# Sample attention on four column quarters, cache pages laid over 32 partitions

**Profiler page.** The page is one execution under the profiler, slowest core; times in us unless marked ns, Lnnn a source line. Parts: engine busy times, 40 slices in busy tenths (PEclk is TensorE's granted clock), DMA queues, the critical chain, the costliest instruction groups (busy, mean ns, idle before and its releaser), DMA issues. The chain is left out here.

```text
span 2082.5 us, 33259 instructions
## 1 busy us (share of the span) xinstructions
PE 1894.5 (91%) x12569; PEld 1587.9 (76%) x12569; DVE 1196.7 (57%) x2352; ACT 682.7 (33%) x1376; POOL 281.1 (13%) x317
## 2 busy tenths in 40 slices
PE   5999999986599977998999699999999999999997
PEld 5888899885278864666554287999899999999996
DVE  4275488999866647763333367455554454455546
ACT  5332257562623323553322144311121221211113
POOL 4324323211610002001133100000000000000000
PEclk9999999998699986999999799999999999999998
DMA  5224322111010006205998462211111111111102
GB/s 152 73 67 120 100 74 72 41 31 54 9 42 3 2 6 230 75 2 171 305 324 293 142 218 71 82 41 41 41 41 41 42 50 41 49 63 41 41 31 86
DMA packets 121979, 177.33 MB, mean 85 GB/s; under 512 B 33256, under 2 KB 73833, under 8 KB 121692
## 3 DMA queue, kind: packets, MB, share of 16 engines
q1 hardware_dynamic: 104476, 118.05, 17.7%
q0 software_dynamic: 17344, 57.16, 8.7%
HBM read 156.64 MB, written 18.01 MB: 84 GB/s over the span
## 5 line engine op out<-in xcount | busy, mean ns | idle before, releaser
L2602 PE MATMUL banks<-front_h_hi,front_w_hi 128*128 128x364 f32 (+2 forms) x744 | 258.0, 347 | 23.9 <-POOL front_w_lo L635 10.0
L2602 PE MATMUL banks<-h_hi,ml_up_hi 128*128 128x364 f32 (+1 forms) x768 | 253.6, 330 | 1.8 <-DVE h_lo L2793 1.8
L2604 PE MATMUL banks<-h_hi,ml_up_lo 128*128 128x364 f32 (+1 forms) x768 | 253.5, 330 | 0.0
L2603 PE MATMUL banks<-h_lo,ml_up_hi 128*128 128x364 f32 (+1 forms) x768 | 253.5, 330 | 0.0
L2603 PE MATMUL banks<-front_h_lo,front_w_hi 128*128 128x364 f32 (+2 forms) x744 | 250.1, 336 | 0.0
L2604 PE MATMUL banks<-front_h_hi,front_w_lo 128*128 128x364 f32 (+2 forms) x744 | 249.9, 336 | 0.0
L3030 DVE TENSOR_TENSOR x<-x,banks 128x512 f32<-128x512 f32 x256 | 175.8, 687 | 126.1 <-PE banks L2604 125.9
L2602 PE MATMUL banks<-ml_down_hi,ml_hid_hi 128*128 128x512 f32 x512 | 200.1, 391 | 2.5 <-DVE ml_hid_lo L3008 2.5
L2603 PE MATMUL banks<-ml_down_lo,ml_hid_hi 128*128 128x512 f32 x512 | 199.8, 390 | 0.0
L2604 PE MATMUL banks<-ml_down_hi,ml_hid_lo 128*128 128x512 f32 x512 | 199.8, 390 | 0.0
L299 DVE TENSOR_SCALAR_CACHE_REDUCE work<-arena,work 128x384 bf16<-128x384 f32 (+5 forms) x194 | 176.1, 957 | 1.0 <-issue 0.3
(11 more groups left out here) (457 smaller groups left out, 3419.5 us busy)
## 6 DMA issues: line engine op xcount, KB each, us to landing
upper<-in_cache_k SPq DMA_DIRECT2D x128, 256.0 KB, 4.2
upper<-in_cache_v POOLq DMA_DIRECT2D x112, 256.0 KB, 4.4
arena<-in_w_up SPq DMA_DIRECT2D x32, 512.0 KB, 4.1
arena<-in_w_down SPq DMA_DIRECT2D x32, 512.0 KB, 5.3
work<-in_w_in POOLq DMA_DIRECT2D x30, 512.0 KB, 4.6
op_raw<-in_w_out SPq DMA_DIRECT2D x24, 512.0 KB, 3.7
arena<-in_x_prompt SPq DMA_DIRECT2D x8, 512.0 KB, 5.5
upper<-in_cache_v SPq DMA_DIRECT2D x16, 256.0 KB, 4.1
```

The source lines that it names most:

```text
L2602: pe.matmul(out, lh, rh, start=start, stop=False)
L2603: pe.matmul(out, lh, rl, start=False, stop=False)
L2604: return pe.matmul(out, ll, rh, start=False, stop=stop)
```

**Old kernel.**

| | before |
|---|---|
| median of 3 timed runs | 2087.03 us (2085.52 to 2087.48) |
| span of the profiled execution | 2082.5 us |
| TensorE matmul busy | 1894.5 us, 91% |
| VectorE, ScalarE, GpSimd busy | 57%, 33%, 13% |
| first key transposes to last value product | 955.3 to 1182.9 us |
| mean granted TensorE clock | 0.953 |

**Reference program.**

```python
k_past = cache_k[l][page_table].reshape(bs, past, N_HEADS_ATT, HEAD_DIM_ATT)   # 8 x 2048 x 8 x 64, f32
v_past = cache_v[l][page_table].reshape(bs, past, N_HEADS_ATT, HEAD_DIM_ATT)
...
s = jnp.einsum('bqhd,bqkhd->bhqk', q, kg, preferred_element_type=f32) * (HEAD_DIM_ATT ** -0.5)
s = jnp.where(valid[:, None], s, -jnp.inf)      # 256 keys kept for each query
p = jax.nn.softmax(s, axis=-1)
o = jnp.einsum('bhqk,bqkhd->bqhd', p.astype(vg.dtype), vg, preferred_element_type=f32)
```

**Modification.** The score bank is laid out by head pairs (four quarters of 32 rows: 2 batches, 2 heads, 8 queries) and no longer by batches (two halves of 64). A key product multiplies one block of a batch's keys with 32 query columns, those of the other batch being zero. A value product takes 32 weight columns of a head pair and only the 128 value columns of that pair; the output of the pair of batches fills 256 columns of the bank instead of 512. A page is loaded as 32 rows of four successive tokens (8 KB) into one quarter of the partitions, and four pages fill the slot; the mask is read in that order of tokens.

```diff
-                    m[(2 * i + b2) * DS + q, b2 * 64 + h * DS + q] = 1
+                    m[(2 * i + b2) * DS + q, h // 2 * 32 + b2 * 16 + h % 2 * DS + q] = 1
...
-            src = cache[0, bass.ds(page, 1), :, :, :].rearrange("a p h d -> p (a h d)")
-            q.dma_start(ring[n % KV_RING][:, p, :], src).then_inc(sems[n % KV_RING], 16)
+            src = cache[0, bass.ds(page, 1), :, :, :].rearrange("a (r j) h d -> r (a j h d)", j=4)
+            dst = ring[n % KV_RING][p * 32:(p + 1) * 32].rearrange("r j n -> r (j n)")
+            q.dma_start(dst, src).then_inc(sems[n % KV_RING], 16)
...
-    qblk = k.view(m.take(DB * 4 * 64), DB * 4, 64)
+    qblk = k.view(m.take(DB * 4 * 32), DB * 4, 32)
...
-    osb = k.psC[:, 0:512]
+    osb = k.psC[:, 0:2 * P]
...
             def mask_product(it, bank, at, w):
-                pe.matmul(bank[:, 0:w], k.b["sel_at"][0:NS, it * P:(it + 1) * P], k.maskS[0:NS, at:at + w], start=True, stop=False,
+                mask = k.maskS[0:NS, at:at + w]
+                if w == 512:
+                    mask = mask.rearrange("q (g r j) -> q j g r", g=4, j=4)
+                pe.matmul(bank[:, 0:w], k.b["sel_at"][0:NS, it * P:(it + 1) * P], mask, start=True, stop=False,
                           skip_group_check=True)
...
-                for p in range(4):
-                    for b2 in range(2):
-                        last = pe.matmul(bank[b2 * 64:(b2 + 1) * 64, :], qblk[:, (2 * it + b2) * 4 + p, :], kts[(2 * m + b2) % 4][:, p, :],
-                                         start=False, stop=(p == 3), skip_group_check=True)
+                for b2 in range(2):
+                    for p in range(4):
+                        last = pe.matmul(bank[p * 32:(p + 1) * 32, :], qblk[:, (2 * it + b2) * 4 + p, :], kts[(2 * m + b2) % 4][:, p, :],
+                                         start=False, stop=(b2 == 1), skip_group_check=True)
...
                 for j in range(4):
                     for b2 in range(2):
-                        last = pe.matmul(k.psum[6][b2 * 64:(b2 + 1) * 64, :], PT[:, 4 * c + j, b2 * 64:(b2 + 1) * 64],
-                                         ring[(n + b2) % KV_RING][:, j, :], start=(c == 0 and j == 0), stop=False)
+                        for p in range(4):
+                            last = pe.matmul(k.psum[6][p * 32:(p + 1) * 32, b2 * P:(b2 + 1) * P], PT[:, 4 * c + j, p * 32:(p + 1) * 32],
+                                             ring[(n + b2) % KV_RING][:, j, p * P:(p + 1) * P],
+                                             start=(c == 0 and j == 0 and b2 == 0), stop=False, skip_group_check=True)
...
-                for p in range(4):
-                    last = pe.transpose(k.psum[7][:, p * P:(p + 1) * P], osb[:, p * P:(p + 1) * P], k.c["ident"])
+                for b2 in range(2):
+                    last = pe.transpose(k.psum[7][:, b2 * P:(b2 + 1) * P], osb[:, b2 * P:(b2 + 1) * P], k.c["ident"])
```

More of the change, by code:

```diff
@@ L2389, in _ @@
             last.then_inc(prep_pe, 1)
-            pe.wait_ge(prep, 9)
+            pe.wait_ge(prep, 2 * H + 1)
             def turn(n):
@@ L2426, in new_keys @@
                 mask_product(it, bank, PAST, NS)
-                for p in range(4):
-                    for b2 in range(2):
-                        last = pe.matmul(bank[b2 * 64:(b2 + 1) * 64, 0:NS], qblk[:, (2 * it + b2) * 4 + p, :], ktn[:, p, :],
-                                         start=False, stop=(p == 3), skip_group_check=True)
+                for b2 in range(2):
+                    for p in range(4):
+                        last = pe.matmul(bank[p * 32:(p + 1) * 32, 0:NS], qblk[:, (2 * it + b2) * 4 + p, :], ktn[:, p, :],
+                                         start=False, stop=(b2 == 1), skip_group_check=True)
                 last.then_inc(scores, 1)
@@ L2437, in turn_weights @@
                     if it:
-                        pe.wait_ge(laid, 8 * it)
+                        pe.wait_ge(laid, 4 * it)
                 if n:
@@ L2482, in values_step @@
                     for b2 in range(2):
-                        last = pe.matmul(k.psum[6][b2 * 64:(b2 + 1) * 64, :], PT[0:NS, NPG, b2 * 64:(b2 + 1) * 64], k.psA[0:NS, 2 * AW:3 * AW],
-                                         start=False, stop=True)
+                        for p in range(4):
+                            last = pe.matmul(k.psum[6][p * 32:(p + 1) * 32, b2 * P:(b2 + 1) * P], PT[0:NS, NPG, p * 32:(p + 1) * 32],
+                                             k.psA[0:NS, 2 * AW + p * P:2 * AW + (p + 1) * P], start=False, stop=True, skip_group_check=True)
                     last.then_inc(out, 1)
@@ L2544, in _ @@
                 lo, p = (h % 2) * HD, h // 2
-                dst = qblk.rearrange("d (b p) n -> d b p n", p=4)[lo:lo + HD, :, p, h * DS:(h + 1) * DS]
-                dve.tensor_copy(dst, k.psum[6][lo:lo + HD, p * NS:(p + 1) * NS].rearrange("d (b q) -> d b q", b=DB)).then_inc(prep, 1)
+                for b2 in range(2):
+                    at = (2 * b2 + h % 2) * DS
+                    dst = qblk.rearrange("d (i b p) n -> d i b p n", b=2, p=4)[lo:lo + HD, :, b2, p, at:at + DS]
+                    src = k.psum[6][lo:lo + HD, p * NS:(p + 1) * NS].rearrange("d (i b q) -> d i b q", b=2, q=DS)[:, :, b2, :]
+                    dve.tensor_copy(dst, src).then_inc(prep, 1)
             dve.tensor_copy(ktn.rearrange("p a n -> p (a n)"), k.psum[7][:, 0:4 * NS]).then_inc(prep, 1)
@@ L2559, in lay_output @@
                 dve.wait_ge(o_turned, it + 1)
[L2560 to L2564, removed]
+                for b2 in range(2):
+                    for h2 in range(2):
+                        rows, at = slice(h2 * HD, (h2 + 1) * HD), SEQ + (2 * it + b2) * DS
+                        src = k.psum[7][rows, b2 * P:(b2 + 1) * P].rearrange("d (p n) -> d p n", p=4)
+                        src = src[:, :, (2 * b2 + h2) * DS:(2 * b2 + h2 + 1) * DS]
+                        dve.tensor_copy(mix[rows, 0:4, at:at + DS], src).then_inc(laid, 1)
             def values_step(it, c):
@@ L2578, in values_step @@
                         dve.wait_ge(o_turned, it)
-                    dve.tensor_scalar(osb, k.psum[6][:, :], stat[:, 2, it:it + 1], None, ALU.mult).then_inc(out_kept, 1)
+                    dve.tensor_scalar(osb, k.psum[6][:, 0:2 * P], stat[:, 2, it:it + 1], None, ALU.mult).then_inc(out_kept, 1)
             keep_keys(dve, dve.tensor_copy, (1, 3), kept_v, 0)
```

**After the run.** New time over old: 1.0267, so slower.

The change made the kernel slower: 2140.61 us against 2086.95 us (medians of four runs each), a ratio of 1.0267 (95% interval 1.0246 to 1.0288). The profiled execution of the kernel after took 2141.69 us, with a span of 2139.9 us against 2082.5.

The account below looks back on a forecast made before the run. It took TensorE, nearly always busy, and the page loads close behind to bound the sample attention. Score products 27 us less and value products 20 less made 47, other effects roughly cancelling; 30 counted: 2057 us, range 2035 to 2160.

Parts of the forecast that it names:

- TensorE's saving: Sample attention: score and value products on quarters save 47 us of TensorE time, of which 30 reach the end.
- the value products: Sample attention: 1,024 records of 128 columns instead of 256 of 512, at 42 ns; 62.9 us becomes about 43, 20 less.
- the products of keys and queries, the scores: Sample attention: four at once instead of two, about 1.7 us a pair instead of 3.4; 27 us less over 16 pairs.
- the loads hide a part: Sample attention: page loads, at 387 GB/s not under 154 us, let only 30 of 47 us reach the end.
- the rate of the new loads: Page loads of the sample attention: the 2057 us forecast reckoned with 387 GB/s for 59.6 MB or so.
- The halved rate: Page loads into 32 partitions: about 194 GB/s, 307 us instead of 220, kernel some 2165 us; slower 0.42.
- two queues with pages in different quarters: Page loads: queues with several pages outstanding fill each other's gaps, against the full loss of rate; no size given.
- its own rival: Page loads: landing in 32 partitions halves DMA delivery to about 194 GB/s, some 2165 us; slower 0.42.

**Why the prediction was wrong.**

The main cause: a page of the cache that lands in 32 neighbouring partitions comes in at 211 to 228 GB/s with all DMA engines busy, instead of at up to 387 over 128 partitions. The kernel before moves about 59.6 MB between 960 and 1180 us; at the 219 GB/s that the kernel with the change averages there, this takes an estimated 59.6 / 0.219 = 272 us instead of 220, 52 us more, and the kernel measured 53.7 us more. With the old loads alone put back the kernel took 2056.33 us (0.9865 of the time before, 0.9849 to 0.9882); with the new loads alone, and the products left as they were, 2137.97 us, against 2085.22 for the kernel before beside both.

The Trainium skill states this mechanism: in "SBUF — State Buffer", section "Door 1: The DMA port swizzle", 32 neighbouring partitions reach 8 of 16 ports, with an asymptote of about 218 GB/s. The 211 to 228 GB/s of the change lie close to that figure; the same loads with the old products reached 248, above it.

- **TensorE's saving had the right size, for the value products by luck.** The prediction said 27 us less for the products of keys and queries, the scores (four at a time instead of two) and 20 us less for the value products (1,024 small records at 42 ns, the distance of the new-key products before). Measured with the change: 58.62 to 33.56 us and 62.94 to 42.43 us, 25.1 and 20.5 us less. But 42 ns is not what such a record costs. The 64 value records of a pair took 1.95 us, 30 ns each, in a stretch with a granted clock of 1.00, and 3.64 us behind a wait of 3.84 us for a page, in a stretch with 0.59; the average of 41 ns mixes the two. The new-key products themselves fell from 2.7 to 1.7 us for 64 records. With the old loads put back, and fewer waits, the two groups took 31.52 and 37.0 us, 27.1 and 25.9 less.
- **That the loads hide a part was right, for loads at the old rate.** The prediction counted 30 of the 47 us, because the loads were already close to full, and gave 2057 us. With the products on quarters and the old loads the kernel took 2056.33 us, with the engines at 384 to 387 GB/s for 80 us on end. That the two times agree so closely is partly luck: 53 us of product time were saved, not 47, and 28.9 of them reached the end.
- **The step that failed is the rate of the new loads.** The forecast of 2057 us took over the rate of 387 GB/s, although no load of that form stood in the trace. The halved rate was named as the strongest way to slower, at 194 GB/s and 2165 us, with a chance of 0.42 for slower; it came at 211 to 228 GB/s and 2140.61 us. What was put against it, that two queues with pages in different quarters would fill each other's gaps, did not happen with the change: from 960 to 1020 us, with almost only the key queue loading, 216 to 228 GB/s; from 1020 to 1200 us, with both queues loading, 211 to 225. With the new loads and the old products a little of it shows, 219 to 221 GB/s in the first of these spans and up to 248 in the second, which is far from 387.
- The Trainium skill, "SBUF — State Buffer", section "Can I just issue two DMAs to hit both halves?", says that two transfers to different halves serialize, only 6% faster than one. The traces agree in kind: the second queue added nothing with the change, and at most 12% (248 against 221 GB/s) with the old products.
- **TensorE then hardly counted.** With the change it waited 97.1 us for pages, where it had waited 4.7, and the new loads with the old, slower products gave nearly the same time as the change (2137.97 against 2140.61 us).
- **The form of the row was not it.** With 2 KB pieces into the same 32 neighbours the kernel took 2142.65 us. With the 8 KB rows kept and the 32 partitions taken four apart it took 2061.4 us and moved up to 407 GB/s. What the runs show is that the neighbourhood of the partitions, not the length of a row and not the number of partitions, takes the rate down. That such a page reaches only 8 of 16 ports is what the Trainium skill states ("SBUF — State Buffer", "Door 1: The DMA port swizzle"); no run here set 64 neighbours against 32. It also stays open why several pages for different quarters, under way at once, hardly add up to more.

**What to carry to other kernels.**

Before a load is laid in a part of the partitions, look at the DMA share of the stage: where the engines are near full, as here, what a narrower landing loses goes to the end, and the 45.6 us that TensorE saved did not pay for it. If the layout needs few partitions for each transfer, try them spread over the whole width, with the order of the tokens following: with every fourth partition instead of 32 neighbours the kernel took 2061.4 us instead of 2140.61. A forecast should not take a rate from loads of another form when its own rival says that the form sets the rate.

**What the runs showed of the hardware.**

- The share of busy DMA engines does not tell a good rate from a bad one: 1.04 at 387 GB/s over the whole width (kernel before), 1.02 at 211 into 32 neighbouring partitions (kernel with the change).
- The order in which the mask is read costs TensorE: its 64x512 bf16 product took 401 ns on average with the tokens in order, 607 with every fourth token (the change), and 1038 with every 128th token, four to a run (the kernel whose pages lie in every fourth partition), 16.6 us for 16. Groups by shape, the kernel before (930 to 1240 us) and the one with every fourth partition (930 to 1260 us):

```profile
L2402 PE MATMUL banks<-upper,arena 64*128 64x512 bf16 x16 | 6.4, 401 | 0.0
...
L2406 PE MATMUL banks<-upper,arena 64*128 64x512 bf16 x16 | 16.6, 1038 | 0.0
```

- Behind a long wait for a page TensorE ran at a lower clock. Timeline of TensorE, kernel with the change:

```profile
1017.05 1.97 PE L2399 MATMUL banks<-arena,upper 128*128 128x128 f32 x16 [0.39 <-DMA upper<-in_cache_k]
...
1099.89 3.67 PE L2399 MATMUL banks<-arena,upper 128*128 128x128 f32 x16 [5.55 <-DMA upper<-in_cache_k]
```

The 16 transposes of a key unit took 3.67 us after 5.55 us of idleness, against 1.97 us for the same work at 1017.05 us behind a wait of 0.39. The mean granted clock was 0.76 of full speed between 1100 and 1120 us and 1.00 between 1000 and 1020 us: part of the work ran at 1.2 GHz instead of 2.4. As the loads set the end, it should have changed little; no run measured it by itself.
